# Divisors from a block of ones between the two heads' values, and one exponential for both heads

## What was changed

The values are stored with 64 columns of ones between the two heads' 64 columns. Head 0 takes columns 0 to 127 as weights and head 1 columns 64 to 191, so one matmul gives the weighted values in one half of the partitions and the divisor, repeated, in the other. The separate divisor matmuls are gone, and the four banks of sums become two pairs that chunks take in turn. The scores of both heads signal once, and one exponential covers both banks (1,024 columns). VectorE alone divides at a chunk's end, straight from PSUM; GpSimd only issues the loads of the modulation weights. To make room, the output projection's input shares the memory of the keys, a buffer of the feed-forward convolution moves to the region of the exponentials, and SyncE's loads of layer 1 wait for the end of layer 0's convolutions.

The plan of the slots, the memory, and TensorE's part:

```diff
@@ -372,12 +370,10 @@
                 head("q", l, j, ti)
         soon, late = mods_after(l)
         for pi, (ci, ki) in enumerate(pairs_of(l)):
-            for hh in range(2):
-                mh.add(("p", l, pi, hh), 1, "p")
+            mh.add(("p", l, pi), 2, "m")
             if pi in soon:
                 ring.add(("wmod", l + 1, soon[pi]))
             if ki == len(chunks_of(l)[ci][2]) - 1:
-                rs.add(("num", l, ci))
                 tf.add(("den", l, ci))
         for blk in late:
             ring.add(("wmod", l + 1, blk))
@@ -437,7 +433,9 @@
         big = sb("big", [128, 8, NT], BF16)
         pbuf = sb("pbuf", [128, 2, NT], BF16)
         KTt = sb("KTt", [128, NT], BF16)
-        Vt = sb("Vt", [128, 18, 128], BF16)
+
+
+        VA = sb("VA", [128, 18, 192], BF16)
         cbt = sb("cbt", [128, NCB], BF16)
         identf = sb("identf_sb", [128, 128], F32)
         smalls = sb("smalls_sb", [128, NS], F32)
@@ -450,9 +448,11 @@
         rs = sb("rs", [128, 2, 512], F32)
         tb = sb("tb", [128, 2, 512], BF16)
         mreg = sb("mreg", [128, 6, 512], BF16)
-        ytp = sb("ytp", [128, 2, 512], BF16)
+
+        ytp = KTt[:, 0:1024].rearrange("p (a b) -> p a b", a=2)
         epsc = sb("epsc", [128, 1], F32)
-        banks = [es.enter_context(nc.psum_tensor(f"ps{i}", [128, 512], F32)) for i in range(8)]
+        ps = es.enter_context(nc.psum_tensor("ps", [128, 8, 512], F32))
+        banks = [ps[:, i, :] for i in range(8)]
 
         sems = {}
 
@@ -531,7 +531,7 @@
         xcs = big[:, 0:4, :].rearrange("p a b -> p (a b)").rearrange("p (t k s c) -> p t k s c", t=18, k=2, s=2)
         xp = big[:, 0:2, :].rearrange("p a b -> p (a b)").rearrange("p (t c) -> p t c", t=18)
         ca = KTt[:, :]
-        cb2 = Vt[:, :, :].rearrange("p t c -> p (t c)")
+        cb2 = mreg[:, :, :].rearrange("p a b -> p (a b)")
         ost = stage[:, 0:8192].rearrange("p (z s d) -> p z s d", z=2, s=4)
 
         def wslot(g):
@@ -615,8 +615,8 @@
                     rows = slice(hh * 64, (hh + 1) * 64)
                     bk = claim("s", l, pi, hh, b=2 * (pi % 2) + hh)
                     pe.wait_ge(at("kT", l, 0, tile_of(kt)), at("qT", l, j, ti))
-                    mm(bk[:, 0:CW[ti]], [(KTt[rows, kt * 128:(kt + 1) * 128], big[rows, j, cols(ti)])]).then_inc(
-                        *up(acc_done, ("s", l, pi, hh)))
+                    ins = mm(bk[:, 0:CW[ti]], [(KTt[rows, kt * 128:(kt + 1) * 128], big[rows, j, cols(ti)])])
+                ins.then_inc(*up(acc_done, ("s", l, pi)))
 
             def out_proj(l, c, ti, last):
                 wo = ring_at(("wout", l, c))
@@ -740,17 +740,14 @@
                     kt = kts[ki]
                     first_, last_ = ki == 0, ki == len(kts) - 1
                     W = CW[ti]
+                    ab = 4 + 2 * (ci % 2)
+                    p = mh2_at(("p", l, pi))
                     for hh in range(2):
                         if first_:
-                            claim("av", l, ci, hh, b=4 + hh)
-                            claim("dn", l, ci, hh, b=6 + hh)
-                        p = mreg[:, mhp.slot[("p", l, pi, hh)], 0:W]
-                        pe.wait_ge(at("p", l, pi, hh), at("V", l, kt // 4))
-                        ins = mm(banks[4 + hh][:, 0:W], [(Vt[:, kt, :], p)], first_, last_)
-                        if last_:
-                            ins.then_inc(*up(acc_done, ("av", l, ci, hh)))
-                        mm(banks[6 + hh][:, 0:W], [(cbs(CB_ONE), p)], first_, last_).then_inc(
-                            *up(acc_done, *([("dn", l, ci, hh)] if last_ else []), frees=[("p", l, pi, hh)]))
+                            claim("av", l, ci, hh, b=ab + hh)
+                        pe.wait_ge(at("p", l, pi), at("V", l, kt // 4), at("ones"))
+                        ins = mm(banks[ab + hh][:, 0:W], [(VA[:, kt, hh * 64:hh * 64 + 128], p[:, hh, 0:W])], first_, last_)
+                    ins.then_inc(*up(acc_done, *([("av", l, ci)] if last_ else []), frees=[("p", l, pi)]))
                     if pi in soon:
                         mod_block(l + 1, soon[pi], b=2 * (pi % 2))
                 for blk in late:
```

ScalarE's part, VectorE's, GpSimd's and SyncE's:

```diff
@@ -857,8 +854,11 @@
                     head("k", l, 0, ti, ("kp", l, ti))
                 for g in range(5):
                     nt = 4 if g < 4 else 2
-                    evac(Vt[:, g * 4:g * 4 + nt, :], bank("vp", l, g)[:, 0:nt * 128].rearrange("p (t c) -> p t c", t=nt),
-                         ("vp", l, g), ("V", l, g))
+                    v4 = bank("vp", l, g)[:, 0:nt * 128].rearrange("p (t h c) -> p t h c", t=nt, h=2)
+                    act.wait_ge(at("vp", l, g))
+                    e.activation(out=VA[:, g * 4:g * 4 + nt, 0:64], in_=v4[:, :, 0, :], func=AF.Identity).then_inc(*up(evac_done))
+                    e.activation(out=VA[:, g * 4:g * 4 + nt, 128:192], in_=v4[:, :, 1, :], func=AF.Identity).then_inc(
+                        *up(evac_done, ("V", l, g), frees=[("vp", l, g)]))
                 for half in range(2):
                     for ti in full:
                         evac(big[:, 6 + half, cols(ti)], bank("fp", l, half, ti)[:, 0:CW[ti]], ("fp", l, half, ti), ("fx", l, half, ti))
@@ -897,16 +897,11 @@
                 for pi, (ci, ki) in enumerate(pairs_of(l)):
                     ti, j, kts = chunks_l[ci]
                     W = CW[ti]
-                    for hh in range(2):
-                        n = ("p", l, pi, hh)
-                        act.wait_ge(at("s", l, pi, hh), free(*mhp.prior[n]))
-                        e.activation(out=mreg[:, mhp.slot[n], 0:W], in_=bank("s", l, pi, hh)[:, 0:W], func=AF.Exp, scale=0.125).then_inc(
-                            *up(exp_done, n, frees=[("s", l, pi, hh)]))
-                    if ki == len(kts) - 1:
-                        act.wait_ge(free(*rsp.prior[("num", l, ci)]))
-                        evac(rs_at(("num", l, ci), W)[64:128], bank("av", l, ci, 1)[64:128, 0:W], ("av", l, ci, 1), ("num1", l, ci))
-                        act.wait_ge(free(*tfp.prior[("den", l, ci)]))
-                        evac(tf_at(("den", l, ci), W)[64:128], bank("dn", l, ci, 1)[64:128, 0:W], ("dn", l, ci, 1), ("den1", l, ci))
+                    n = ("p", l, pi)
+                    b0 = 2 * (pi % 2)
+                    act.wait_ge(at("s", l, pi), free(*mhp.prior[n]))
+                    e.activation(out=mh2_at(n)[:, :, 0:W], in_=ps[:, b0:b0 + 2, 0:W], func=AF.Exp, scale=0.125).then_inc(
+                        *up(exp_done, n, frees=[("s", l, pi, 0), ("s", l, pi, 1)]))
 
                 for c in range(8):
                     for ti in full:
@@ -1016,6 +1011,7 @@
                                            dst[:, c0:c0 + n - 1], ALU.mult, ALU.add).then_inc(*up(conv_done, name))
 
             e.memset(epsc[:, :], EPS).then_inc(*up(vec_done, ("eps",)))
+            e.memset(VA[:, :, 64:128], 1.0).then_inc(*up(vec_done, ("ones",)))
             for blk in range(24):
                 mod_block(0, blk)
 
@@ -1059,15 +1055,18 @@
                     if pi in soon:
                         mod_block(l + 1, soon[pi])
                     if ki == len(kts) - 1:
-                        num, den = rs_at(("num", l, ci), W), tf_at(("den", l, ci), W)
-                        dve.wait_ge(at("av", l, ci, 0), free(*rsp.prior[("num", l, ci)]))
-                        e.tensor_copy(num[0:64], bank("av", l, ci, 0)[0:64, 0:W]).then_inc(
-                            *up(quot_done, ("num0", l, ci), frees=[("av", l, ci, 0)]))
-                        dve.wait_ge(at("dn", l, ci, 0), free(*tfp.prior[("den", l, ci)]))
-                        e.tensor_copy(den[0:64], bank("dn", l, ci, 0)[0:64, 0:W]).then_inc(
-                            *up(quot_done, ("den0", l, ci), frees=[("dn", l, ci, 0)]))
-                        dve.wait_ge(at("den0", l, ci), at("den1", l, ci))
+                        den = tf_at(("den", l, ci), W)
+                        a0, a1 = bank("av", l, ci, 0), bank("av", l, ci, 1)
+                        dve.wait_ge(at("av", l, ci), free(*tfp.prior[("den", l, ci)]))
+                        e.tensor_copy(den[0:64], a0[64:128, 0:W]).then_inc(*up(quot_done))
+                        e.tensor_copy(den[64:128], a1[0:64, 0:W]).then_inc(*up(quot_done, ("divisors", l, ci)))
+                        dve.wait_ge(at("divisors", l, ci))
                         e.reciprocal(den, den).then_inc(*up(quot_done, ("rec", l, ci)))
+                        dve.wait_ge(at("rec", l, ci))
+                        e.tensor_tensor(big[0:64, j, cols(ti)], a0[0:64, 0:W], den[0:64], ALU.mult).then_inc(
+                            *up(quot_done, frees=[("av", l, ci, 0)]))
+                        e.tensor_tensor(big[64:128, j, cols(ti)], a1[64:128, 0:W], den[64:128], ALU.mult).then_inc(
+                            *up(quot_done, ("ao", l, j, ti), frees=[("av", l, ci, 1), ("den", l, ci)]))
                 for blk in late:
                     mod_block(l + 1, blk)
 
@@ -1173,19 +1172,9 @@
```

(22 more changed lines are left out.)

## What the kernel has to compute

```python
def attend_blocked(q, k, v):
    ...
    scale = HEAD_DIM ** -0.5

    def one_block(qq):
        s = jnp.einsum("bqkgd,bskd->bkgqs", qq, k).astype(jnp.float32) * scale
        p = jax.nn.softmax(s, axis=-1).astype(v.dtype)
        return jnp.einsum("bkgqs,bskd->bqkgd", p, v)
    ...
def token_mixers(...):
    ...
    o_attn = attend_blocked(q, k, v) @ w_br_attn
    ...
    y = g[:, :, 0] * o_attn + g[:, :, 1] * o_sc + g[:, :, 2] * o_f + g[:, :, 3] * o_p
    return y @ w_out
```

## The kernel as it stood

| what | value |
| --- | --- |
| median of 3 runs | 4065.18 us (4048.57 to 4092.61) |
| the profiled execution | 4048.88 us |
| its span on the slowest core | 4047.0 us |
| TensorE busy | 3207.5 us, 79% of the span |
| VectorE, ScalarE, GpSimd busy | 1968.5, 1483.8, 476.5 us |
| exponentials of attention | 1,168, 626.5 us busy |
| divisor matmuls (ones and exponentials) | 1,168, 453.2 us busy |
| value matmuls | 428.1 us busy |
| one reciprocal of a chunk's divisors, 128x512 | 3.35 us |
| one sigmoid of ScalarE from PSUM, 512 and 256 columns | 0.60 and 0.38 us |
| TensorE's granted clock, 2600 to 2900 us (attention, layer 1) | 1.00 |
| the same, 560 to 900 us (attention, layer 0) | 0.91 to 0.95 |

### Its profile

The page is one execution under the profiler, slowest core; times in us unless marked ns, Lnnn a source line. Parts: engine busy times, 40 slices in busy tenths (PEclk is TensorE's granted clock), DMA queues, the critical chain, the costliest instruction groups (busy, mean ns, idle before and its releaser), DMA issues.

```text
span 4047.0 us, 49944 instructions; the slowest of 8 cores (4026.7 to 4047.0 us)
## 1 busy us (share of the span) xinstructions
PE 3207.5 (79%) x15381; PEld 1382.5 (34%) x15660; DVE 1968.5 (49%) x2539; ACT 1483.8 (37%) x2622; POOL 476.5 (12%) x518
## 2 busy tenths in 40 slices
PE   3379578878888887887777677899988887888885
PEld 2135222222444433443332334222233332333332
DVE  0502512111556568777777404211146667777775
ACT  2323466667211124222223314788821113222224
POOL 0000210100233220000000001000023331000000
PEclk7599889999989888998988898999989998999996
DMA  8352111210110122111110341000011112111102
GB/s 188 61 151 57 39 32 27 37 32 16 26 33 17 33 41 40 27 27 27 26 17 1 73 135 35 6 1 1 1 33 33 33 33 48 32 32 32 32 5 83
DMA packets 56700, 162.08 MB, mean 40 GB/s; under 512 B 5888, under 2 KB 6912, under 8 KB 54912
## 3 DMA queue, kind: packets, MB, share of 16 engines
q0 software_dynamic: 26784, 95.56, 13.6%
q1 hardware_dynamic: 29664, 63.31, 5.1%
HBM read 246.02 MB, written 8.39 MB: 63 GB/s over the span
## 4 chain that ended last, share of the span: by engine, by line
PE 61%; DVE 14%; DMA 11%; issue 7%; ACT 4%; POOL 2%; DVEq 0%; ACTq 0%; SPq 0%; POOLq 0%; another core or an unknown queue 0%
PE ps L566 60%; DMA ring<-wbr 3%; DMA mreg<-dftl 3%; DMA ring<-wmod 3%; DVE tf L974 2%; DVE Vt L1012 2%; DVE KTt L1012 2%; DVE Vt L1015 2%; ACT pbuf L840 2%; DMA big<-x 1%; DVE tf L1070 1%; DVE tb L986 1%; DVE latT L1081 1%; POOL tf L1156 1%; DVE KTt L1009 1%
## 5 line engine op out<-in xcount | busy, mean ns | idle before, releaser
L566 PE MATMUL ps<-hT,ring 128*128 128x512 bf16 (+1 forms) x6296 | 1424.5, 380 | 128.1 <-DMA ring<-win 61.0
L566 PEld LDWEIGHTS ps<-hT,ring 128*128 128x128 bf16 x6416 | 642.4, 101 | 830.4 <-issue 186.1
L903 ACT ACTIVATE mreg<-ps 128x512 bf16<-128x512 f32 (+1 forms) x1168 | 626.5, 592 | 199.8 <-PE ps L566 199.0
L566 PE MATMUL ps<-big 128*128 128x512 bf16 (+1 forms) x1552 | 351.0, 387 | 187.3 <-DVE big L1115 183.4
L566 PE MATMUL ps<-mreg,cbt 128*128 128x512 bf16 (+1 forms) x1168 | 453.2, 388 | 14.3 <-issue 7.0
L566 PE MATMUL ps<-mreg,Vt 128*128 128x512 bf16 (+1 forms) x1092 | 428.1, 392 | 39.9 <-ACT mreg L903 39.9
L840 ACT ACTIVATE pbuf<-ps 128x512 bf16<-128x512 f32 (+1 forms) x396 | 203.3, 589 | 636.1 <-PE ps L566 527.7
L916 ACT ACTIVATE tb<-ps 128x512 bf16<-128x512 f32 (+1 forms) x288 | 165.1, 573 | 720.3 <-PE ps L566 716.8
L1081 DVE SCALAR_TENSOR_TENSOR latT<-ps,vecs,latT 128x512 f32<-128x512 f32 x512 | 341.1, 742 | 0.0
L1124 DVE SCALAR_TENSOR_TENSOR latT<-ps,vecs,latT 128x512 f32<-128x512 f32 x384 | 282.5, 749 | 55.3 <-PE ps L566 20.6
L566 PEld LDWEIGHTS ps<-big 128*128 128x128 bf16 x1584 | 161.2, 103 | 377.9 <-issue 219.5
(11 more groups left out here) (84 smaller groups left out, 2655.2 us busy)
## 6 DMA issues: line engine op xcount, KB each, us to landing
mreg<-dftl SPq DMA_DIRECT2D x128, 256.0 KB, 2.9
ring<-wmod POOLq DMA_DIRECT2D x48, 512.0 KB, 8.2
ring<-win POOLq DMA_DIRECT2D x48, 512.0 KB, 6.6
ring<-wup POOLq DMA_DIRECT2D x44, 512.0 KB, 5.2
big<-wdn POOLq DMA_DIRECT2D x12, 1024.0 KB, 8.8
mreg<-rope SPq DMA_DIRECT2D x40, 256.0 KB, 2.6
big<-x SPq DMA_DIRECT2D x4, 2048.0 KB, 13.5
out<-big SPq DMA_DIRECT2D x4, 2048.0 KB, 6.6
```

The source lines that it names most:

```text
L566: ins = e.matmul(out, a, b, start=start and i == 0, stop=stop and i == n - 1)
L903: e.activation(out=mreg[:, mhp.slot[n], 0:W], in_=bank("s", l, pi, hh)[:, 0:W], func=AF.Exp, scale=0.125).then_inc(*up(exp_done, n, frees= ...
```

## A guess before measuring

The prediction took attention to be bound by TensorE, closely followed by ScalarE, which would become the limit. Savings of 132 + 40 + 35 - 10, about 200 us, led to 3,860 us, 8 times in 10 between 3,800 and 3,930.

## Timing with the edit

The kernel now needs 5.9% less time.

The changed kernel took 3814.73 us as the median of its runs (3811.84 to 3815.72), against 4048.57 to 4092.61 us before. The ratio is 0.9406, with a 95% interval of 0.9368 to 0.9444; the two profiled executions are 235 us apart. That is inside the range that was forecast, and faster than its middle. In some executions of any kernel one half of the chip shows a lower granted clock and the time is longer; they are left out here, and one of 3817.37 us of the kernel with two exponentials, where four cores had 0.88 to 0.89 instead of 0.90, counts in that kernel's ratio alone.

A forecast was written before the change was run, and what follows sets the result against it.

The forecast's parts named there:

- The main cause: Attention: TensorE is the bound; leaving out two divisor matmuls shortens its round by about 0.43 us, to 0.86 us.
- The steady pair: Attention's steady state: a pair falls from 1.29 us to 1.06 us, saving 132 us over 576 full-width pairs.
- The round trip: Attention: the way from an exponential through two value matmuls and later scores to ScalarE adds a little, giving 1.06 us.
- The ends of chunks: Attention's chunk ends: a second pair of banks returns most of about 1.6 us each, 40 us over 32 chunks.
- loads of modulation weights: Layer 0's attention: loads no longer behind quotients on GpSimd's queue run ahead, saving 35 us.
- VectorE's longer division: Attention: VectorE's division, with a reciprocal of 3.35 us, can hold a modulation bank now and then, costing some 10 us.
- These four terms: Attention: 132 us from pairs, 40 from chunk ends, 35 from layer 0's loads, less 10 for division; about 200 us.
- the last term: Around attention: split value copies and later rope and DFT loads cost a few us; freed next-stage loads return as much.
- TensorE's falling to its lower clock: Throughout attention: TensorE, waiting for exponentials, slows to over 2.3 us a pair, some 4,500 us in all; held unlikely.

## Review

### Why the prediction was right

The forecast was 3,860 us, between 3,800 and 3,930, and faster by over 1%; the kernel took 3,815 us. The main cause was the one named: attention was bound by TensorE, at 1.29 us for a pair (one key tile, two heads), and the change takes two of its six matmuls away. With the value matmuls issued twice, and all else of the change kept, a pair took 1.31 us instead of 1.09 and the kernel 3,944 us: putting those two matmuls back costs 130 us, over half of the 235 us that were won.

Term by term:

- The steady pair was forecast at 1.06 us, 132 us saved in all; it is 1.09 us, so 0.20 us are saved at each of 576 pairs, 115 us. The forecast said ScalarE would become the limit, with a little added by the round trip. The round trip is in fact the whole limit: an exponential of 1.02 us, 0.15 us to the value matmuls, 0.52 us to the next scores and 0.49 us back make the 2.18 us in which two pairs pass, and ScalarE waits 0.24 us of them. With an exponential and a signal for each head, ScalarE ran without a wait in layer 1 at 1.02 us a pair and the kernel took 3,774 us, 40 us less than the changed one; with two exponentials but one joint signal it took 3,831 us, at 1.12 us a pair. So one part of the change, the joint hand-over of both heads, costs 57 us with narrow exponentials and 40 with the wide one. The Trainium skill, ScalarE: Activation LUTs, section What ACT_TABLE_LOAD costs, gives an activation with immediate scale and bias 186 ns and 0.833 ns a column, and 93 ns of overlap in a row. The trace agrees within 2%: 1.023 us for 1,024 columns where an estimate by that is 1.039, and 0.51 us in a row for 512 where it is 0.52.
- The ends of chunks (a chunk is 512 queries of two heads against all keys) were to give back 40 us, as a second pair of sum banks leaves nothing to wait for there. Layer 1's attention became 79 us shorter, 58 of them by the steady pair; the other 21 us are half of the 40, in one of two layers. They need the second pair of banks: with one pair alone the kernel took 4,026 us, since TensorE then waits for the longer division on VectorE at each chunk's end, 5.69 us in most and 183.7 us in all.
- In layer 0, loads of modulation weights that no longer stand behind divisions on GpSimd's queue were to bring 35 us, and VectorE's longer division to cost 10. The waits for those weights went from 44.9 us to none, and the scores' waits for VectorE's modulation sums from 14.5 to 28.1 us: 45 and 14.
- These four terms were to make 197 us; attention gave 204. That they meet so closely is in part luck. With layer 0's chunk ends put at layer 1's 21 us they measure 115 + 42 + 45 - 14, or 188 us, and some 15 us of layer 0's gain belong to none of them; what they are is not shown.
- The step that was mis-sized is the last term: that the loads for the stage after attention, no longer behind divisions on GpSimd's queue, return no more than the few us that copying the values in two parts and later loads on SyncE cost. The two stretches ahead of attention, where those costs fall, grew by 1.8 us in all. The stretch from the last exponential to the next stage's first sigmoid went from 16.9 to 3.0 us in layer 0, and from the end of layer 1's attention to the end of the kernel 18.7 us went: 33 us, nearly all of the 35 us by which the sum was too small. The profile before shows it as waits of 12.95 and 2.75 us for the next stage's weights, which the prediction gave no price. With the loads held again behind the divisions the waits were back: TensorE waited 13.57 us at that place in layer 0 and 14.30 in layer 1.
- TensorE's falling to its lower clock was the strongest way to be slower. It didn't come about: with waits of 0.35 us in every second pair the granted clock was 1.00 in layer 1's attention, as before. Its price, over 2.3 us a pair and 4,500 us in all, was wrong as well: it counts the five slots of the kernel before (two scores side by side and four others), and the changed pair has three. At the lower clock a pair of the changed loop took 1.51 us, seen where one pair of sum banks made TensorE wait; 0.42 us more at 576 pairs is an estimate of 240 us, about 4,060 us in all, about as long as before.

How much the freed queue is worth showed only when it was held again: with the loads put back behind the divisions, the kernel took 3,915 us, 100 us more. That is more than the 78 us that freeing it had won (44.9 us of waits for modulation weights, 33 us from the stages' starts on): with faster pairs around them, the waits for modulation weights alone came to 80.0 us. These parts are not independent savings: 130 us for the two matmuls, 212 for the second pair of banks and 100 for the queue are the costs of taking each part out of the changed kernel, not shares of a sum.

### What to carry to other kernels

When the bound engine loses work, write down the next loop as a round of hand-overs, with both directions of signalling in it, and not as the busiest engine's time: here two engines at 80 to 90% busy made the pace. A signal for each half of the work opened the loop; one joint signal for both had closed it, with a wide instruction and with two narrow ones. A faster stage can make a late load dearer (44.9 us of waits before, 80.0 us in the faster loop), so look at each queue's order around the stage and at its end before counting the gain. Direct use of a sum bank by a slow operation needs a second bank, or the wait comes back several times as long (about 1.6 us at a chunk's end before, 5.69 us here).

### What the runs showed of the hardware

A wait of TensorE can cost twice. In the kernel with one pair of sum banks, a wait of 5.69 us was followed by some four pairs at the lower of the two clock levels, 1.2 GHz (two value matmuls in 1.03 us instead of 0.59), and the stretch's granted clock was 0.81 to 0.83; waits of 0.35 us left it at 1.00. A wait of 3.63 us in layer 0 of the kernel before was followed by full matmuls 0.41 to 0.43 us apart (starts at 594.43, 594.84, 595.26 and 595.69 us), where they are 0.21 to 0.22 us apart before that wait. The Trainium skill, TensorE: Matmul & The Clock Gate, section Wait — 56ns, not 53.3ns?, gives matmuls of 512 columns 426.7 ns from start to start at the lower level and 215.7 at the upper; the trace agrees, with 0.41 to 0.43 us at the lower level and 0.21 to 0.22 at the upper.

An exponential that reads two neighbouring banks in one instruction runs as one of 1,024 columns, with no cost for the border that the trace would show: 256 columns took 0.38 us, 512 columns 0.60 and these 1.02, which is 0.21 to 0.22 us for each 256 more.

And a change between the half-height score matmuls and the full ones costs TensorE about 0.1 us each way. In the kernel before:

```profile
2780.37 0.39 PE L566 MATMUL ps<-big,KTt 64*128 64x512 bf16 x2
2780.69 0.10 PEld L566 LDWEIGHTS ps<-mreg,Vt 128*128 128x128 bf16 x1 [0.23 <-issue]
2780.69 0.39 PE L566 MATMUL ps<-mreg,Vt 128*128 128x512 bf16 x1
2780.70 0.10 PEld L566 LDWEIGHTS ps<-mreg,cbt 128*128 128x128 bf16 x1
...
2780.92 0.38 PE L566 MATMUL ps<-mreg,cbt 128*128 128x512 bf16 x1
...
2781.35 0.38 PE L566 MATMUL ps<-mreg,cbt 128*128 128x512 bf16 x1
```

Full ones start 0.21 to 0.22 us apart, but the next scores (2781.66) 0.31 us after the last full one, and the first full one 0.32 us after the scores. Between full ones the load of the next weights starts a matmul ahead (2780.70 for 2780.92); after such a change it starts with its matmul (2780.69). Its 0.10 us is as long as what is lost, but no run shows that this is the cause.
